# Layer 1's linear-attention query for a core's own 133 tokens in plain f32 instead of for all 512 in split form

**Trace summary.** The page is one execution under the profiler, slowest core; times in us unless marked ns, Lnnn a source line. Parts: engine busy times, 40 slices in busy tenths (PEclk is TensorE's granted clock), DMA queues, the critical chain, the costliest instruction groups (busy, mean ns, idle before and its releaser), DMA issues.

```text
span 820.7 us, 13457 instructions; the slowest of 8 cores (814.3 to 820.7 us)
## 1 busy us (share of the span) xinstructions
PE 763.9 (93%) x5567; PEld 623.8 (76%) x5567; DVE 381.9 (47%) x710; ACT 278.7 (34%) x493; POOL 149.8 (18%) x80
## 2 busy tenths in 40 slices
PE   2799999999999999999999989999999999999765
PEld 2466677777788877877779679999999997766543
DVE  2365672567776575877338954000013352333201
ACT  4143443458778238363424541000101211021001
POOL 2122144226551472224400000000000000000000
PEclk9899999999999999999999999999999999999998
DMA  8978731262410265111609999999984999999994
GB/s 232 318 228 250 230 97 41 69 184 86 142 69 36 103 199 211 52 52 53 230 1 286 339 346 325 322 307 344 299 291 155 310 341 336 340 322 340 337 341 169
DMA packets 35432, 179.17 MB, mean 218 GB/s; under 512 B 4998, under 2 KB 6156, under 8 KB 18732
## 3 DMA queue, kind: packets, MB, share of 16 engines
q1 hardware_dynamic: 31692, 165.70, 61.1%
q10 hardware_dynamic: 3680, 12.62, 5.1%
HBM read 178.04 MB, written 0.26 MB: 217 GB/s over the span
## 4 chain that ended last, share of the span: by engine, by line
PE 69%; DMA 14%; DVE 6%; SPq 4%; ACT 3%; issue 2%; POOL 1%; ACTq 0%; DVEq 0%; POOLq 0%
PE ps L1633 15%; PE ps L2203 8%; PE ps L1722 5%; PE ps L1724 5%; PE ps L2138 5%; PE ps L1723 5%; DMA ring<-ffn_in_stream 4%; DMA ring<-ffn_out_stream 4%; SPq L738 4%; PE ps L1474 3%; PE ps L1475 3%; PE ps L1476 3%; DMA gate_w<-w_ada 3%; DMA ada_w<-w_ada 2%; DMA raw_both<-layer_stream 2%
## 5 line engine op out<-in xcount | busy, mean ns | idle before, releaser
L1633 PE MATMUL ps<-hw,ring 128*128 128x130 f32 x1152 | 130.9, 275 | 0.2 <-DVE hw L2760 0.2
L1633 PEld LDWEIGHTS ps<-hw,ring 128*128 128x128 f32 x1152 | 130.0, 190 | 1.2 <-ACT rn L1336 0.8
L899 POOL TENSOR_TENSOR wl_both<-raw_both,wh_both 128x1024 fp32r<-128x1024 f32 x31 | 76.7, 2490 | 127.6 <-ACT wh_both L1128 70.8
L1722 PE MATMUL ps<-wh_both,xh 128*128 128x512 f32 x192 | 78.4, 408 | 1.3 <-ACT u_in L1109 0.7
L2203 PE MATMUL ps<-ring,h_own 128*64 128x256 f32 x608 | 72.4, 380 | 6.5 <-DMA ring<-ffn_in_stream 6.5
L1724 PE MATMUL ps<-wl_both,xh 128*128 128x512 f32 x192 | 75.1, 391 | 0.0
L1723 PE MATMUL ps<-wh_both,xl 128*128 128x512 f32 x192 | 74.9, 390 | 0.0
L877 POOL TENSOR_TENSOR wl_both<-raw_both,wh_both 128x1024 fp32r<-128x1024 f32 x20 | 49.7, 2510 | 110.1 <-ACT wh_both L959 106.0
L2203 PEld LDWEIGHTS ps<-ring,h_own 128*64 128x64 f32 x608 | 41.9, 137 | 22.8 <-DVE turned L2830 5.2
L1474 PE MATMUL ps<-xh,wh_both 128*128 128x512 f32 x128 | 52.8, 412 | 1.2 <-ACT q L1109 0.6
L2561 DVE SCALAR_TENSOR_TENSOR conv<-u_in,conv_w,conv 128x512 f32<-128x512 f32 x48 | 52.3, 1090 | 1.7
(11 more groups left out here) (378 smaller groups left out, 1299.8 us busy)
## 6 DMA issues: line engine op xcount, KB each, us to landing
ring<-ffn_in_stream SPq DMA_DIRECT2D x44, 1024.0 KB, 28.8
ring<-own_stream SPq DMA_DIRECT2D x28, 1024.0 KB, 12.9
raw_both<-layer_stream SPq DMA_DIRECT2D x26, 1024.0 KB, 9.1
ring<-mixer_stream SPq DMA_DIRECT2D x12, 1024.0 KB, 7.9
ring<-layer_stream SPq DMA_DIRECT2D x10, 1024.0 KB, 16.5
ring<-ffn_out_stream SPq DMA_DIRECT2D x10, 1024.0 KB, 32.6
ada_w<-w_ada SPq DMA_DIRECT2D x16, 512.0 KB, 16.1
ada_late<-w_ada ACTq DMA_DIRECT2D x16, 512.0 KB, 9.1
```

The source lines that it names most:

```text
L899: last = nc.gpsimd.tensor_tensor(wl_both[:, :, cols], raw_both[:, :, cols], wh_both[:, :, cols].bitcast(F32), ALU.subtract)
L1633: last = nc.tensor.matmul(ps[:, bank + t, 0:width], wt[:, at_:at_ + P], src(k), start=(k == 0), stop=(k == KT - 1))
L1722: nc.tensor.matmul(dst, xh[:, k, cols], wh_both[:, :, w], start=(k == 0), stop=False)
```

**Timings so far.**

| | before |
|---|---|
| time, median of 3 | 835.9 us (825.85 to 855.0) |
| profiled execution, its own time | 822.43 us |
| its span, slowest core (core 5) | 820.7 us (cores 814.3 to 820.7) |
| TensorE matmul busy | 763.9 us (93%) |
| VectorE / ScalarE / GpSimd busy | 381.9 / 278.7 / 149.8 us |
| mean granted TensorE clock, core 5 | 0.991 |

**Task.**

```python
h = rms_norm(x, norm_g[l]) * (1.0 + scale[:, None]) + shift[:, None]
proj = h @ w_in[l]
gq, gk, gv, glr, gz, dq, dk, dv, dz = split_columns(proj)          # gq, gk: 256 columns, gv: 512
gqkv = silu(causal_depthwise_conv(concatenate([gq, gk, gv]), conv_w[l]))   # 4 taps: a token and 3 before it
gq, gk, gv = split(gqkv, [256, 512])
# gla: states from gk, gv and the decay; then, by token,
o = einsum('bnchk,nbhkv->bnchv', q, states)                        # gq is used here alone
```

**Modification.** The gq unit of layer 1 leaves the raw stream. Its raw load, rounding, split, three-product matmuls and convolution over 512 tokens are gone; counts of semaphores are raised where the missing unit would have raised them, and the key pair's second unit is rounded one unit earlier. The unit becomes load 0 of the ring. The window gets the three tokens before it (WQ = 133), with its norm; a new stage `gq` multiplies the ring's weights with the window, and `gq_act` convolves and applies the activation. In `second_order` all stages stand four parts earlier where they follow the conv units; `window_norm` comes after part 9 instead of 10.

```diff
-L1_RAW = (tuple(range(L_CONV, L_CONV + L_Q)) + ...
+L1_RAW = ((0,) + tuple(range(L_CONV, L_CONV + L_Q)) + ...
-    parts = [("part", stage, j, p) for stage, n in (("conv", L_CONV), ("k", L_K), ("v", L_V))
+    parts = [("part", stage, j, p) for stage, n in (("conv", L_CONV - 1), ("k", L_K), ("v", L_V))
...
-    for m in range(KT):
-        put(2 * m + 2, "conv", m)
-    put(14, "conv_act", range(0, 4))
-    put(19, "conv_act", range(4, KT))
-    put(21, "k_sums", 0)
-    put(21, "turn_k")
+    for m in range(2, KT):
+        put(2 * m - 2, "conv", m)
+    put(10, "conv_act", range(2, 4))
+    put(13, "gq")
+    put(15, "gq_act")
+    put(15, "conv_act", range(4, KT))
+    put(17, "k_sums", 0)
+    put(17, "turn_k")
...
 # SyncE, raw loads of layer 1
-                            load_pair(dram[c0:c1], size, i, chunk)
+                            load_pair(dram[c0 + (n == 1 and c0 == 0):c1], size, i, chunk)
 # SyncE, ring loads (after all raw loads)
-                elif n == 3:
+                elif n == 4:
                     sp.wait_ge(tile_done, 2 * (UNIT0["layer1"] + UNITS1))
-                elif n == RING - 1:
-                    sp.wait_ge(picked, 1)
+                elif n == RING:
+                    sp.wait_ge(picked, 2)
...
 # ScalarE, emptying a conv unit
                     if t and stage == "conv" and j < 2:
-                        take_high(unit + 2)
+                        if unit + 2 == SKIPPED:
+                            half_high(unit + 4, 0)
+                            half_high(unit + 4, 1)
+                        else:
+                            take_high(unit + 2)
...
 # ScalarE
+                    elif stage == "gq":
+                        act.wait_ge(w_tile, TILE["gq"] + 2)
+                        bank = 2 * SLOT[PAIR["gq"]]
+                        nc.scalar.activation(u_q[:], ps[:, bank:bank + 2, 0:WQ], ACT.Copy
+                                             ).then_inc(pair_free[SLOT[PAIR["gq"]]], 1)
+                    elif stage == "gq_act":
+                        act.wait_ge(picked, 1)
+                        nc.scalar.activation(qg[:], qg[:], ACT.Silu).then_inc(conv_act, 2)
...
 # TensorE
+            whole_back = (lambda k: hq[:, k]), WQ
+                    elif stage == "gq":
+                        feature_pair((whole_back, whole_back), lambda k: (w_h, k + 1))
...
 # VectorE
+                        select(xq[:, :, 0:BACK], [(b, x_pad[:, :, b * P - BACK:b * P]) for b in range(1, TB)])
+                    elif stage == "gq_act":
+                        dve.wait_ge(*pair_read(PAIR["gq"]))
+                        before_ = u_q[:, :, 0:BACK + 1]
+                        link(nc.vector.tensor_scalar(before_, before_, edge[:, 0:1], None, ALU.mult))
+                        for m in range(2):
+                            link(nc.vector.tensor_scalar(qg[:, m], u_q[:, m, 0:W], conv_w[:, 1, m, 0:1], None, ALU.mult))
+                        for j in range(1, CONV_K):
+                            for m in range(2):
+                                link(nc.vector.scalar_tensor_tensor(
+                                    out=qg[:, m], in0=u_q[:, m, j:j + W], scalar=conv_w[:, 1, m, j:j + 1],
+                                    in1=qg[:, m], op0=ALU.mult, op1=ALU.add))
+                        dve.sem_inc(picked, 1)
...
-            gq = conv[:, 0:2]
-            select(qg[:, :, 1:P + 1], [(b, gq[:, :, b * P:b * P + P]) for b in range(TB)])
-            select(qg[:, :, 0:1], [(b, gq[:, :, b * P - 1:b * P]) for b in range(1, TB)])
-            select(qg[:, :, W - 1:W], [(b, gq[:, :, b * P + P:b * P + P + 1]) for b in range(TB - 1)])
```

More of the change, by code:

```diff
@@ L57 @@
 UNITS1 = L_CONV + L_K + L_V
+SKIPPED = L_UNITS + L_CONV - 1
 CHUNK0 = {"layer0": 0, "layer1": L_UNITS}
@@ L62 @@
 W = P + 2
+BACK = CONV_K - 1
+WQ = W + BACK
 RING = 14
-L1_RAW = (tuple(range(L_CONV, L_CONV + L_Q)) + tuple(range(L_CONV + L_Q + L_K + L_V, L_CONV + L_Q + L_K + L_V + L_Z))
+L1_RAW = ((0,) + tuple(range(L_CONV, L_CONV + L_Q)) + tuple(range(L_CONV + L_Q + L_K + L_V, L_CONV + L_Q + L_K + L_V + L_Z))
           + tuple(range(L_CONV + L_Q + L_K + L_V + L_Z, L_UNITS)))
@@ L133 @@
             unit_of[e] = len(unit_of)
-SGU_LOAD = 2 * len(L1_RAW) + 8
+SGU_LOAD = 2 * len(L1_RAW) + 7
 (TABLES_SLOT, SECOND_SLOT, VALUES_SLOT, PROBS_SLOT, CONV_SLOT, TAPS_SLOT, WINDOW_SLOT, STATES_SLOT,
  KEYS_SLOT) = range(RING, RING + 9)
-JOINS = {20: STATES_SLOT, 21: VALUES_SLOT, 22: PROBS_SLOT, 23: KEYS_SLOT, SGU_LOAD: TABLES_SLOT, V_FIRST + 19: SECOND_SLOT,
+JOINS = {21: STATES_SLOT, 22: VALUES_SLOT, 23: PROBS_SLOT, 24: KEYS_SLOT, SGU_LOAD: TABLES_SLOT, V_FIRST + 19: SECOND_SLOT,
          V_FIRST + 23: CONV_SLOT, V_FIRST + 24: TAPS_SLOT, V_FIRST + 33: WINDOW_SLOT}
@@ L146 @@
 for n in range(len(stream)):
+    if n == 3:
+        turn_.insert(0, turn_.pop(turn_.index(0)))
     while n not in JOINS and n >= LEAVES.get(turn_[0], len(stream)):
@@ L157 @@
 PAIR, TILE, pairs, tiles_ = {}, {}, 0, 0
-for name, n_pairs, n_tiles in (("q", L_Q, 2), ("z", L_Z, 2), ("mix", L_OUT, 2), ("ff1_in", FT, 2), ("ff1_out", KT, 2), ("v", M_V, 1),
+for name, n_pairs, n_tiles in (("gq", 1, 2), ("q", L_Q, 2), ("z", L_Z, 2), ("mix", L_OUT, 2), ("ff1_in", FT, 2), ("ff1_out", KT, 2), ("v", M_V, 1),
                                ("cx", M_CX, 2)):
@@ L162 @@
     tiles_ += len(OUT_ENDS) if name == "ff1_out" else n_pairs * n_tiles
-SLOT = [0, 1, 2, 2, 1, 1] + [(1, 0, 2)[n % 3] for n in range(pairs - L_Q - L_Z)]
+SLOT = [1, 0, 1, 2, 2, 1, 1] + [(1, 0, 2)[n % 3] for n in range(pairs - 1 - L_Q - L_Z)]
 STEPS = HEADS * TB
@@ L256, in second_order @@
 def second_order():
-    parts = [("part", stage, j, p) for stage, n in (("conv", L_CONV), ("k", L_K), ("v", L_V))
+    parts = [("part", stage, j, p) for stage, n in (("conv", L_CONV - 1), ("k", L_K), ("v", L_V))
              for j in range(n) for p in range(4)]
     after = {1: ["gate_rows"], 3: ["lr", "gate_turn"], 6: ["gate"], 7: ["gate_ln"], 5: ["window_x"],
-             10: ["window_norm"], 11: ["decay"], 13: ["decay_turn"], 26: ["k_norm"]}
+             9: ["window_norm"], 11: ["decay"], 13: ["decay_turn"], 22: ["k_norm"]}
     after = {n: [(stage,) for stage in stages] for n, stages in after.items()}
@@ L266, in put @@
         after.setdefault(n, []).append(stage)
-    for m in range(KT):
-        put(2 * m + 2, "conv", m)
-    put(14, "conv_act", range(0, 4))
-    put(19, "conv_act", range(4, KT))
-    put(21, "k_sums", 0)
-    put(21, "turn_k")
+    for m in range(2, KT):
[6 more added lines that the diff above has]
+    put(17, "turn_k")
     for tb in range(TB):
-        put(21 + tb, "turn_v", tb)
-    put(25, "k_sums", 1)
+        put(17 + tb, "turn_v", tb)
+    put(21, "k_sums", 1)
     for tb in range(TB):
-        put(25 + 2 * tb, "outer", tb)
-    put(29, "turn_keys", (0, 1))
-    put(31, "turn_keys", (2, 3))
+        put(21 + 2 * tb, "outer", tb)
+    put(25, "turn_keys", (0, 1))
+    put(27, "turn_keys", (2, 3))
     order = []
@@ L506, in over @@
             return made
-        xw, sdw, rw, rn = over(at_od, ("xw", [P, KT, W]), ("sdw", [P, W]), ("rw", [P, W]), ("rn", [P, HEADS, W]))
-        hw, q_raw, qg = over(at_q, ("hw", [P, KT, W]), ("q_raw", [P, HEADS, W]), ("qg", [P, 2, W]))
+        xq, sdq, rq, rn = over(at_od, ("xq", [P, KT, WQ]), ("sdq", [P, WQ]), ("rq", [P, WQ]), ("rn", [P, HEADS, W]))
+        hq, q_raw, qg = over(at_q, ("hq", [P, KT, WQ]), ("q_raw", [P, HEADS, W]), ("qg", [P, 2, W]))
+        xw, hw, sdw, rw = xq[:, :, BACK:WQ], hq[:, :, BACK:WQ], sdq[:, 0:W], rq[:, 0:W]
+        u_q = at("u_q", [P, 2, WQ], F32, at_q + 4 * KT * WQ)
+        sqq = at("sqq", [P, KT, WQ], F32, at_second)
         sqw, qn, q_beside = over(at_second, ("sqw", [P, KT, W]), ("qn", [P, HEADS, W]),
@@ L520, in build @@
         ffw = at("ffw", [P, FT, W], F32, at_conv)
-        act_out = at("act_out", [P, 3, 2, W], F32, at_q + 4 * KT * W)
+        act_out = at("act_out", [P, 3, 2, W], F32, at_q + 4 * KT * WQ)
         sq_own, silu_own = over(at_od, ("sq_own", [P, KT, OWN]), ("silu_own", [P, 3, OWN]))
         hv = at("hv", [P, KT, W], F32, at_conv + 4 * FT * W)
-        x_own = at("x_own", [P, KT, OWN], F32, at_od + 4 * KT * W + 2 * 544)
+        x_own = at("x_own", [P, KT, OWN], F32, at_od + 4 * KT * WQ + 2 * 544)
         prod, prod_own, ss_v, a_pre = over(at_ks, ("prod", [P, 2, W]), ("prod_own", [P, 2, OWN + 2]), ("ss_v", [P, 8]),
@@ L757, in load_pair @@
                     sp.wait_ge(w_ready, i * 2 + (chunk + u - 1))
-                    sp.dma_start(raw[u][:, 0:size], dram[i * 2 + u]).then_inc(raw_landed[u], 16)
+                    if i * 2 + chunk + u == SKIPPED:
+                        sp.sem_inc(raw_landed[u], 16)
+                    else:
+                        sp.dma_start(raw[u][:, 0:size], dram[i * 2 + u]).then_inc(raw_landed[u], 16)
             def next_loads(pieces):
@@ L867, in _, with split @@
             pool.wait_ge(pool_step, 16)
-            def split(size, i, chunk, plain, u, halves=False):
```

(48 more changed lines are left out.)

**Outcome.** Run time went up by 1.2%.

| | before | after |
|---|---|---|
| time, median of 10 | 836.19 us (818.5 to 871.47) | 849.64 us (829.83 to 877.46) |
| ratio to before, 95% interval | | 1.0115 (1.0071 to 1.0159) |
| profiled execution, its own time / span | 822.43 / 820.7 us | 830.91 / 829.2 us |
| TensorE matmul busy | 763.9 us | 759.4 us |

The ratio is about 9.5 us of the profiled 822.43 us, on the slower side. The spread within each column comes from executions in which one die or both had a lower granted TensorE clock (six of the ten of the changed kernel); the ratio leaves them out.

A forecast was written before the change was run, and what follows sets the result against it. TensorE was taken to set the pace in layer 1's projections: -11.0 + 1.8 + 15 = +5.8 us, less about a microsecond of hidden waits, about +5 us on 825.85 us, so 831 us, range 820 to 845.

The forecast's parts named there:

- the removed unit of 16 sets of three products: Layer 1's projections: taking out the query's 16 three-product sets, 0.687 us each, removes 11.0 us from TensorE's path.
- the query's matmuls: Layer 1's query from the ring's weights: 16 new plain f32 matmuls of 133 columns cost about 1.8 us.
- pause before the query's matmuls: After two key parts, TensorE stands still about 15 us for the query's ring load, less if transfers run faster.
- wait for value weights, hidden by the pause: Layer 1's value weights: about a microsecond of waits is hidden by the pause and comes off the sum.
- TensorE sets the pace here: Between 318 and 432 us, layer 1's projections keep TensorE busy over 95% of the time.
- the load comes too late: First ring load, queued behind four key and value loads, lands about 21 us after the keys begin; needed two parts in.
- 14 to 15 us from the load's issue to its landing: First ring load behind two value loads (2 MB, about 10 us): a third MB lands 14 to 15 us after issue.
- the price of the plain f32 matmuls: Priced from 96 ring matmuls of 130 columns in 10.74 us, 0.112 us each; 16 new ones about 1.8 us.
- the shift passes rigidly to the end: Behind layer 1's projections everything shifts rigidly, as the ring's main stream opens only after them; about +5 us.
- The predicted 831 us: Whole kernel: 831 us expected from the lower measured times of before (825.85 us), range 820 to 845.
- The strongest way to the other side: Ring load lands within 12 us of the keys' start, pause 6 us or less: kernel 3 us or more faster, near 822 us.

**Why the prediction had the side and the cause, but not the size.**

The kernel became about 9.5 us slower (ratio 1.0115), where about 5 us had been forecast: 11.0 us gained, 1.8 us paid for new matmuls and some 15 us for one pause. The main cause of the slowdown is shown: TensorE stands still for 9.3 to 13.5 us, according to the core, before the new query matmuls, because their weights are requested behind the two value loads and used only two parts after the keys begin. With that one load put ahead of the value loads the pause is 0 and the kernel goes from 1.0115 to 0.9952 of the time before. On core 6 of the changed kernel the two value loads landed 6.4 and 9.4 us after their issue and the query's load behind them 12.3 us after its own. The Trainium skill (DMA: Bandwidth & Descriptors, Queues, rings and completion order) says that on each DMA engine the descriptors of one such queue are consumed in ring order; the order of these landings agrees.

Point by point, on core 6 of the changed kernel against a core of the kernel before with the full clock, over the stage that begins with the gate's eight matmuls (wgk, glr), ahead of every moved part, and ends with the first ring matmuls of the differential branch (88.4 to 101.6 us, +13.2 us):

| term | predicted, us | measured, us |
|---|---|---|
| the removed unit of 16 sets of three products | -11.0 | -11.0 (16 sets at 0.687) |
| the query's matmuls | +1.8 | +5.6; 3.6 of it at the full clock |
| pause before the query's matmuls | +15 | +13.15 |
| wait for the squares of the window's norm | not counted | +4.3 (1.8 to 6.1) |
| the norm's own matmuls | not counted | +1.9 (2.06 to 3.92, at the lower clock) |
| wait for value weights, hidden by the pause | -1 | 0 (0.6 before and after) |
| wait for ScalarE before the keys | not counted | -0.7 (0.7 to none) |
| sum | about +5 | +13.2 |

- That TensorE sets the pace here, that the removed unit is worth 11.0 us and that the load comes too late were right. The pause was forecast as 15 us; it was 12.6 to 13.5 us on even cores and 9.3 to 9.9 us on odd ones. The forecast took 14 to 15 us from the load's issue to its landing; in the kernel before, the ring's first load, at the same place of the queue, had landed 12.8 us after its issue (core 5).
- The step that failed first is the price of the plain f32 matmuls. The prediction took 96 records in 10.74 us and counted 16 for the new unit. A product of a 128x128 weight tile in plain f32 is listed as two records: the profile of the kernel before has 1152 records for 36 units of 16 tiles, and the new unit shows 32. So the term is 3.6 us and not 1.8 at the full clock. A product of 130 columns takes 0.224 us (two records of 0.112), which is 4.1 cycles a column at 2.4 GHz. The Trainium skill (FP8 and Floating Point Precision, TensorE Precision Notes) says that true FP32 takes four passes; these rows agree.
- The second is that only one pause was looked for. The change sets the window's norm one part of the projections earlier, so TensorE asked for the squares 3.0 us earlier (10.4 instead of 13.4 us behind the start of the gate's matmuls). They came 1.3 us later (16.5 instead of 15.3 us). Of that, 0.9 us stands already at the start of the decay work: VectorE selects the three more tokens ahead of it, and ScalarE does its share of it before the squares. So the wait grew from 1.8 to 6.1 us. With the norm alone put back to its place this wait was 2.1 us and the stage on core 4 about 3.5 us shorter (97.7 against 101.3 us, on another chip), though the later pause was still there.
- The third is what the pauses do to the clock. The prediction priced work at the full clock; during the pause the granted clock fell to 0.50 (1.2 GHz) and the query behind it took 5.85 us instead of 3.81. The Trainium skill (TensorE: Matmul & The Clock Gate, Part 1) names 1.2 GHz as the idle state of this clock; here the trace agrees.
- That the shift passes rigidly to the end held only roughly: the stage grew by 7 to 13 us by core, and counted from its start to the end of the kernel every core grew by 0.5 to 4.5 us less than that. The core that ended last lost 8.5 us of span where its stage lost 11.6 against the last core of before; its waits for the ring in the last stage were 4.4 us shorter (15.7 to 11.3 us). That these are what gave the time back is not shown.
- The predicted 831 us lies among the four shortest executions of the changed kernel (829.83 to 831.29 us), but by luck: it was 825.85 us, the shortest of the three executions of before known then, plus about 5, while the three shortest of the ten now known took 818.5 to 820.0 us and the loss was about twice as large. The median of ten was 849.64 us, above the range of 820 to 845: the range was built around a short execution, although one of those three had taken 855.0 us, and left no room for long ones.

The strongest way to the other side, a pause of 6 us or less, did not come about on any core (9.3 us was the least). Without the pause the change does pay: 0.9952 of the time before with the load moved ahead, 0.9918 with the norm moved back as well.

**What to carry to other kernels.**

When work is moved from one stream of weights to another, its load moves in the queue too: look up which issues stand ahead of it, what each of them waits for, and set the use (or the issue) so that the distance is longer than the landing takes, here 12.3 us behind two megabytes. Count a pause twice: once as time, once for the lower clock behind it. And check every stage that the change sets earlier, not only the new one: a norm moved by one part cost about as much (3.5 us of the stage) as the new matmuls at the full clock (3.6 us).

**What the runs showed of the hardware.**

The pause was shorter on the odd core of every pair of cores (0 and 1, 2 and 3, and so on) in the changed kernel, 9.3 to 9.9 us against 12.6 to 13.5 us, and in each pair that core also came to the stage earlier in its own span (its gate matmuls at 336.9 to 338.1 us, those of the even core at 339.4 to 341.9 us). It goes with the earlier arrival and not with the odd number: with the norm alone put back, core 2 arrived at 349.3 us and paused 9.8 us, core 3 at 351.3 us and paused 13.0 us, and in the other three pairs too the earlier core paused less. The transfers themselves were faster there: on core 1 of the changed kernel the two value loads and the query's load landed 4.9, 7.0 and 9.8 us after their issue, on core 6 after 6.4, 9.4 and 12.3 us. Same bytes, same order, and some 3 to 4 us between neighbours; what makes it was not tried.

Behind a wait of 1.8 us the clock was down for a moment on some cores and not on others. In the kernel before, the granted clock around the norm's matmuls stayed at 1.00 on five cores, where its 16 records took 2.06 us. On the other three it fell for a moment (0.56 to 0.58 from 356 to 360 us on core 2), the records took 2.8 to 3.3 us, and the stage was 1.6 us longer (90.0 against 88.4 us).
